# Stick-breaking attention: projection pieces spread over a head's slots by row length

## The chip, the cores and the metric

One Trainium2 chip, all 8 cores. Each core computes 2 of the 16 sequences by itself. The metric is the device time in microseconds of the slowest core.

## What is computed

Two layers, each: RMSNorm modulated by a condition, one input projection, two mixers, SiLU gate, one output projection, residual. The change touches the odd layer's stick-breaking attention alone (8 heads of 128):

```python
def stick_breaking(q, k, v):
    ...
    for i in range(S // SB_QBLOCK):
        q0, q1 = i * SB_QBLOCK, (i + 1) * SB_QBLOCK
        z = jnp.einsum('bthd,bshd->bhts', q[:, q0:q1], k[:, :q1]).astype(jnp.float32) * scale
        ...
        log_1m = jnp.where(strict, jax.nn.log_sigmoid(-z), 0.0)
        after = lax.cumsum(log_1m, axis=3, reverse=True) - log_1m
        w = jnp.where(strict, jnp.exp(log_beta + after), 0.0)
        outs.append(jnp.einsum('bhts,bshd->bthd', w.astype(v.dtype), v[:, :q1]))
```

## The kernel before

The program is written engine by engine, each with its own instruction order, and semaphores between them. Per core: front (norm, transposes), the even layer for both sequences, then for each sequence of the odd layer the linear attention, the first half of the output projection, the stick-breaking attention (`pe_sb`, `dve_sb`, `act_sb`, `pool_sb`, `sp_sb`), and the second half of the output projection.

The attention goes over 8 heads. A head has 16 rows: row k is the block of 128 queries number 15 − k, so row 0 is the longest (2048 keys) and row 15 the shortest (128). What happens to a row, in order:

- TensorE computes the scores in chunks of up to 512 keys (`Z`, L1196, and a mask matmul, L1199), into three banks in turn.
- ScalarE takes a sigmoid of each chunk into a row buffer (`sig`, L1501). There are four row buffers (LEAD = 4), so row k+4 needs row k's buffer free.
- VectorE runs a product scan over the whole row (`scan`, L1826).
- GpSimd subtracts neighbours to get the weights in bf16 (L707), into one of three buffers. This frees the row buffer.
- SyncE's queue transposes the weights by DMA (L452), into one of four buffers.
- TensorE multiplies by v (`Ost`, L1214), one matmul for each block of 128 keys.

The loop is over slots. In slot k TensorE issues the scores of row k+4 and the outputs of row k−3; VectorE scans row k+4. Between these, TensorE does **pieces** of the input projection: q, k and v of the next head and the gate g of this one, each in four parts of 512 positions, 16 pieces a head. A q, k or g piece is 8 matmuls of 512 columns (L1179), a v piece 32 of 128 (L1165). A k piece is copied out of its bank by VectorE (L1818), a q or v piece by ScalarE (L1487), a g piece by ScalarE twice (L1523, L1524); GpSimd then makes the gate (`pool_gate`, L720) and VectorE multiplies four rows' outputs by it (`ysb`, L1834). Before the change each slot holds exactly one piece:

```python
GATE_SLOT = {1: 0, 5: 1, 9: 2, 13: 3}
PIECE_SLOT = {0: ("k", 0), 2: ("k", 1), 3: ("k", 2), 4: ("k", 3), 6: ("q", 3), 7: ("q", 2), 8: ("v", 0), 10: ("v", 1),
              11: ("v", 2), 12: ("v", 3), 14: ("q", 1), 15: ("q", 0)}
```

Pieces use banks 6 and 3 in turn; `sb_bank_wait` has a piece wait until the one before it in its bank is copied. The 12 pieces of head 0 all stand ahead of its first row. GpSimd issues the weight DMAs of head h+1 (L465, four of them, six ring buffers) at the start of head h, and in the last head, ahead of row 5, the load of the output weights (L474). SyncE's queue waits, before it transposes row R, for the subtraction of R and for the outputs of row R−4 (L451).

Of the kernel before, what the change touches and what calls it, by code (L numbers as in the profile page):

```python
# [67 lines left out]
def piece_bank(k):  # L68

    return 6 if k % 2 == 0 else 3  # L70

K_AT = {}
QV_AT = {}
for _k in sorted(PIECE_SLOT):
    _kind, _tg = PIECE_SLOT[_k]
    if _kind == "k":
        K_AT[_tg] = len(K_AT) + 1
    else:
        QV_AT[_kind, _tg] = len(QV_AT) + 1

# [5 lines left out]
class MK:  # L86
# [1045 lines left out]
    def sb_bank_wait(self, e, H, k):  # L1132

        s = self.s
        used = [j for j in range(k % 2, k, 2) if j in GATE_SLOT or H % 8 < 7]
        if used:
            k = used[-1]
        elif H % 8 > 0:
            H, k = H - 1, NR - 2 + k % 2
        else:  # L1140
            return
        if k in GATE_SLOT:
            e.wait_ge(s.a_G, 4 * H + GATE_SLOT[k] + 1)
        else:
            kind, tg = PIECE_SLOT[k]
            if kind == "k":
                e.wait_ge(s.d_pc, 4 * (H + 1) + K_AT[tg])
            else:
                e.wait_ge(s.a_pc, 8 * (H + 1) + QV_AT[kind, tg])

    def pe_piece(self, e, b, hh, kind, tg, pb, slot=None):
# [32 lines left out]
    def pe_sb(self, e, b):  # L1184
# [32 lines left out]

        for n, k in enumerate(sorted(PIECE_SLOT)):
            if n == 4:

                e.wait_ge(s.d_om, 32 * (4 + 2 * b + 1))
            if n >= 7:
                kind, tg = PIECE_SLOT[sorted(PIECE_SLOT)[n - 7]]
                if kind == "k":
                    e.wait_ge(s.d_pc, 4 * 8 * b + K_AT[tg])
                else:
                    e.wait_ge(s.a_pc, 8 * 8 * b + QV_AT[kind, tg])
            for _ in self.pe_piece(e, b, 0, *PIECE_SLOT[k], banks[PRE_BANKS[n % 7]]):
                pass
        e.wait_ge(s.d_pc, 4 * (8 * b + 1))  # L1230
        e.wait_ge(s.a_pc, 8 * (8 * b + 1))
        for k in range(LEAD):
            for c in range(len(CH[k])):
                Z(8 * b, k, c)
        for hh in range(8):
            H = 8 * b + hh
            for k in range(NR):
                R = NR * H + k
                zh, zk = divmod(k + LEAD, NR)
                nz = len(CH[zk]) if hh + zh < 8 else 0  # L1240
                fill = iter(())
                if k in GATE_SLOT:
                    fill = self.pe_piece(e, b, hh, "g", GROUPS[GATE_SLOT[k]], banks[piece_bank(k)], (H, k))
                elif hh + 1 < 8:
                    fill = self.pe_piece(e, b, hh + 1, *PIECE_SLOT[k], banks[piece_bank(k)], (H, k))
                for n in range(4):
                    if n < nz:
                        Z(H + zh, zk, n)
                    if n % 2 == 0:
                        next(fill, None)  # L1250
                    elif R - OLAG >= NR * 8 * b:
                        Ost(R - OLAG, n // 2)
                for _ in fill:
                    pass
# [219 lines left out]
    def act_sb(self, e, b):  # L1474
# [29 lines left out]
        for n, k in enumerate(sorted(PIECE_SLOT)):  # L1504
            kind, tg = PIECE_SLOT[k]
            if kind != "k":
                piece(0, kind, tg, banks[PRE_BANKS[n % 7]])
        for k in range(LEAD):
            for c in range(len(CH[k])):
                sig(8 * b, k, c)  # L1510
        for hh in range(8):
            H = 8 * b + hh
            for k in range(NR):
                zh, zk = divmod(k + LEAD, NR)
                for n in range(len(CH[zk]) if hh + zh < 8 else 0):
                    sig(H + zh, zk, n)
# [398 lines left out]
```

## Time and profile before

| | us |
|---|---|
| median of 3 runs | 2802.89 (2799.44 to 3003.4) |
| the profiled execution's own time | 2800.62 |
| its span, slowest core (core 3) | 2799.0 |
| spans of the 8 cores | 2768.8 to 2799.0 |
| TensorE busy | 2453.4 (88%) |
| VectorE busy | 1685.5 (60%) |
| GpSimd busy | 1143.9 (41%) |
| attention of sequence 0, of 1 | 1431.8 to 1872.4, 2281.7 to about 2720 |

A row of the timeline gives the start, the busy time, the engine and line, output<-input, shape and count, and in brackets how long the engine was idle ahead of it and who ended that. Several equal instructions in a row are one line. PEclk in the windows is the share of full speed that TensorE was granted. Line numbers are those of the kernel before.

### The profile page before, as it was taken

How to read it: one execution, taken by the hardware profiler on the slowest of the kernel's cores; microseconds unless marked ns; L12 is line 12 of the kernel's file. 1: busy time of each engine (PE TensorE's matmuls, PEld its weight loads, DVE VectorE, ACT ScalarE, POOL GpSimd, SP SyncE). 2: the span in 40 equal slices, each digit the busy share in tenths (PEclk: the TensorE clock that was granted, in tenths of full speed). 3: DMA queues.
4: the chain of work that ended last, by engine and by line, in shares of the span. 5: the costliest groups of instructions: out<-in, count | busy, mean ns of one | idle time of the engine just before them, and what ended most of it. 6: DMA issues, size and time to landing. Idle time of an engine off the chain costs nothing.

```text
span 2799.0 us, 53673 instructions; the slowest of 8 cores (2768.8 to 2799.0 us)
## 1 busy us (share of the span) xinstructions
PE 2453.4 (88%) x16080; PEld 1392.8 (50%) x16080; DVE 1685.5 (60%) x2097; ACT 1189.5 (42%) x2495; POOL 1143.9 (41%) x1010
## 2 busy tenths in 40 slices
PE   4688899989899988999898989957999898998976
PEld 2443384444338444555445655634455544565632
DVE  0345662265576237355558788757555558878767
ACT  1532031343204134566325555546566415555543
POOL 2334103412410331233218788761133307878750
PEclk9699999989999999999999999979999998999989
DMA  9951844275193537331367687697431176687766
GB/s 170 191 79 16 193 139 61 41 236 130 16 222 111 74 66 237 61 54 24 74 181 113 104 116 113 94 180 231 114 54 24 31 219 103 109 109 113 108 121 218
DMA packets 511663, 325.01 MB, mean 116 GB/s; under 512 B 377864, under 2 KB 461832, under 8 KB 511390
## 3 DMA queue, kind: packets, MB, share of 16 engines
q1 hardware_dynamic: 334464, 241.33, 33.0%
q0 software_dynamic: 176928, 80.26, 24.2%
q8 instruction: 146, 2.39, 0.4%
q14 instruction: 125, 1.02, 0.1%
HBM read 263.37 MB, written 67.11 MB: 118 GB/s over the span
## 4 chain that ended last, share of the span: by engine, by line
PE 62%; DMA 12%; DVE 8%; issue 8%; ACT 6%; POOL 3%; SPq 1%; DVEq 0%; ACTq 0%; POOLq 0%
PE bank L805 18%; PE bank L1179 11%; PE bank L957 7%; PE bank L1015 4%; PE bank L1165 4%; PE bank L876 4%; PE bank L1214 4%; PE bank L1196 3%; DMA arena<-xs_scratch 3%; DMA arena<-x 2%; DMA wr<-ada_w 2%; DVE tt L1707 1%; PE bank L1002 1%; DVE arena L1826 1%; PE bank L794 1%
## 5 line engine op out<-in xcount | busy, mean ns | idle before, releaser
L1826 DVE TENSOR_TENSOR_SCAN arena<-arena,bank 128x2048 f32<-128x2048 f32 (+15 forms) x256 | 607.8, 2407 | 167.4 <-ACT arena L1501 166.9
L805 PE MATMUL bank<-hT,wr 128*128 128x512 bf16 x3072 | 699.1, 385 | 10.6 <-DMA arena<-pool_w 7.8
L957 PE MATMUL bank<-ow,yT 128*128 128x512 bf16 x2048 | 471.7, 389 | 24.8 <-DVE tt L1707 24.6
L805 PEld LDWEIGHTS bank<-hT,wr 128*128 128x128 bf16 x3072 | 302.9, 99 | 371.3 <-issue 32.9
L1179 PE MATMUL bank<-hT,wr 128*128 128x512 bf16 x1536 | 417.8, 400 | 53.2 <-DVE arena L1818 53.2
L1501 ACT ACTIVATE arena<-bank 128x512 f32<-128x512 f32 (+3 forms) x640 | 323.2, 537 | 267.2 <-POOL xt L707 90.2
L707 POOL TENSOR_TENSOR xt<-arena 128x1536 bf16<-128x1536 f32 (+15 forms) x171 | 342.1, 2002 | 138.8 <-DVE arena L1826 72.4
L957 PEld LDWEIGHTS bank<-ow,yT 128*128 128x128 bf16 x2048 | 202.9, 100 | 275.9 <-issue 61.9
L1196 PE MATMUL bank<-arena 128*128 128x512 bf16 (+3 forms) x640 | 228.6, 369 | 29.5 <-ACT arena L1501 23.1
L1179 PEld LDWEIGHTS bank<-hT,wr 128*128 128x128 bf16 x1536 | 145.3, 102 | 192.6 <-issue 84.7
L707 POOL TENSOR_TENSOR g<-arena 128x1792 bf16<-128x1792 f32 (+7 forms) x85 | 169.3, 1992 | 73.5 <-DVE arena L1826 40.5
L1707 DVE TENSOR_TENSOR tt<-bank,Gb 128x512 f32<-128x512 f32 x256 | 175.3, 685 | 27.2 <-PE bank L957 23.8
L1214 PE MATMUL bank<-ow,arena 128*128 128x128 bf16 x1904 | 178.2, 220 | 0.0
L1214 PEld LDWEIGHTS bank<-ow,arena 128*128 128x128 bf16 x1904 | 137.3, 98 | 73.6 <-issue 3.8
L1487 ACT ACTIVATE arena<-bank 128x512 bf16<-128x512 f32 x128 | 76.2, 596 | 223.7 <-PE bank L1179 157.0
L535 POOL TENSOR_SCALAR arena<-arena,frstd 128x1024 f32<-128x1024 f32 x64 | 73.3, 1152 | 206.2 <-ACT frstd L1311 206.1
L1692 DVE TENSOR_TENSOR tt<-bank,sg 128x512 f32<-128x512 f32 x64 | 44.3, 692 | 185.8 <-ACT sg L1377 185.8
L794 PE MATMUL bank<-ident_f,arena 128*128 128x128 f32 x512 | 81.7, 316 | 82.4 <-ACT hT L1322 60.2
L608 POOL TENSOR_TENSOR yT<-tt,yT 128x512 bf16<-128x512 f32 x64 | 73.7, 1152 | 157.2 <-DVE tt L1692 157.2
L465 POOL DMA_DIRECT2D wr<-even_in_w x40 | 36.0, 904 | 248.9 <-PE bank L876 245.2
L1165 PE MATMUL bank<-wr,hT 128*128 128x128 bf16 x2048 | 132.9, 219 | 0.0
L1592 DVE TENSOR_SCALAR hT<-bank,A,abT 128x128 bf16<-128x128 f32 x256 | 87.0, 403 | 71.3 <-PE bank L794 71.3
(159 smaller groups left out, 3469.1 us busy)
## 6 DMA issues: line engine op xcount, KB each, us to landing
arena<-xs_scratch SPq DMA_DIRECT2D x80, 512.0 KB, 5.9
arena<-x SPq DMA_DIRECT2D x48, 512.0 KB, 7.5
xs_scratch<-xt SPq DMA_DIRECT2D x48, 512.0 KB, 5.8
xs_scratch<-arena SPq DMA_DIRECT2D x48, 512.0 KB, 5.4
xt<-xs_scratch SPq DMA_DIRECT2D x48, 512.0 KB, 5.5
wr<-even_in_w POOLq DMA_DIRECT2D x40, 512.0 KB, 8.6
wr<-odd_in_w POOLq DMA_DIRECT2D x80, 256.0 KB, 6.3
wr<-ada_w POOLq DMA_DIRECT2D x24, 512.0 KB, 17.8
```

Of the source, the lines that this page charges most:

```text
L707: e.tensor_tensor(w[:, 0:L], P[:, S + 1 - L:S + 1], P[:, S - L:S], op=ALU.subtract).then_inc(s.q_w, 1)
L805: mm = e.matmul(pb[:, :], w[:, kc, :], self.hT[:, kc, tg * 512:(tg + 1) * 512], start=(kc == 0), stop=(kc == 7))
L876: mm = e.matmul(pb[:, q * 256:(q + 1) * 256], self.hT[:, kc, i * 128:(i + 1) * 128], self.wring[slot][:, kc, 0:256], start=(kc == 0), stop ...
L957: mm = e.matmul(self.banks[obanks[n % nb]][:, :], self.yT[:, j, i * 128:(i + 1) * 128], self.ow[:, j, dh * 512:(dh + 1) * 512], start=(j = ...
L1015: mm = e.matmul(banks[2][:, t2 * 256:(t2 + 1) * 256], self.hT[:, kc, i * 128:(i + 1) * 128], w[:, kc, 0:256], start=(kc == 0), stop=(kc == 7))
L1165: mm = e.matmul(pb[:, ti * 128:(ti + 1) * 128], self.hT[:, kc, i * 128:(i + 1) * 128], self.wring[sv][:, kc, 0:128], start=(kc == 0), stop ...
L1179: mm = e.matmul(pb[:, :], w[:, kc, :], self.hT[:, kc, tg * 512:(tg + 1) * 512], start=(kc == 0), stop=(kc == 7))
L1196: mm = e.matmul(pb[:, 0:w], self.sqT[p][:, i * 128:(i + 1) * 128], self.skT[p][:, k0:k0 + w], start=True, stop=(c > 0))
L1214: mm = e.matmul(o, self.sv[p][:, j, :], wT[:, j, :], start=(j == 0), stop=(j == i))
L1501: e.activation(self.P[R % LEAD][:, S - L + k0:S - L + k0 + w], banks[ZBANKS[G % 3]][:, 0:w], AF.Sigmoid, scale=-QS).then_inc(s.a_g, 1)
L1707: e.tensor_tensor(tt[:], self.banks[obanks[(2 * m + dh) % len(obanks)]][:, :], Gb[:, dh * 512:(dh + 1) * 512], op=ALU.mult).then_inc(s.d_o ...
L1826: e.tensor_tensor_scan(row, row, bass.AP(one.tensor, one.offset, [[512, 128], [0, L]]), 1.0, op0=ALU.mult, op1=ALU.mult).then_inc(s.d_P, 1)
```

## The change

The pieces get a new table, by slot: `FILL[slot]` lists pieces as (0 for this head or 1 for the next, kind, part). Slots 12 to 15 and 0 hold two pieces each, slots 1 to 6 one, slots 7 to 11 none. Slots now run from −4, so that the last seven pieces of head 0 and the rest of the order follow from the table. Only five pieces (k0 to k3 and q3) stand ahead of the first row. A piece waits for the piece two before it in the whole order (`fill_evacuated`). Within a slot a half piece follows each of the four score chunks, where before it followed the first and the third. On GpSimd the gates stand after rows 3, 8, 14 and 15, and the weights are issued for heads 0 and 1 at the start and for head h+2 ahead of row 8 of head h.

```diff
-GATE_SLOT = {1: 0, 5: 1, 9: 2, 13: 3}
-PRE_BANKS = (0, 1, 4, 6, 2, 3, 5)
+PRE = (("k", 0), ("k", 1), ("k", 2), ("k", 3), ("q", 3))
+PRE_BANKS = (0, 1, 4, 6, 3)
+FILL = {0: ((0, "g", 0), (0, "q", 0)), 1: ((1, "k", 0),), 2: ((1, "k", 1),), 3: ((1, "k", 2),), 4: ((1, "k", 3),),
...
+POOL_GATE = {3: 0, 8: 1, 14: 2, 15: 3}
...
 def pool_sb
-        self.wload(e, ("sqk", b, 0)); self.wload(e, ("svg", b, 0))
+        for hh in range(2):
+            self.wload(e, ("sqk", b, hh)); self.wload(e, ("svg", b, hh))
...
-            if hh + 1 < 8:
-                self.wload(e, ("sqk", b, hh + 1)); self.wload(e, ("svg", b, hh + 1))
             for k in range(NR):
                 R = NR * H + k
+                if hh < 6 and k == 8:
+                    self.wload(e, ("sqk", b, hh + 2)); self.wload(e, ("svg", b, hh + 2))
...
-                gh, gk = (H, k - LEAD) if k >= LEAD else (H - 1, k - LEAD + NR)
-                if gh >= 8 * b and gk in GATE_SLOT:
-                    self.pool_gate(e, 4 * gh + GATE_SLOT[gk])
+                if k in POOL_GATE:
+                    self.pool_gate(e, 4 * H + POOL_GATE[k])
...
 def pe_sb
-        for n, k in enumerate(sorted(PIECE_SLOT)):
+        for n in range(5):
...
+        def fill(slot):
+
+            for n in FILL_AT[slot]:
+                self.fill_evacuated(e, b, n - 2)
+                hh, kind, tg = FILLS[n]
+                yield from self.pe_piece(e, b, hh, kind, GROUPS[tg] if kind == "g" else tg, banks[piece_bank(n)])
+        for slot in range(FIRST, LAST):
+            R = NR * 8 * b + slot
+            zH, zk = divmod(R + LEAD, NR)
+            nz = len(CH[zk]) if slot + LEAD < LAST else 0
+            f = fill(slot)
+            for n in range(4):
+                if n < nz:
+                    Z(zH, zk, n)
+                next(f, None)
+                if n % 2 == 1 and slot >= OLAG:
+                    Ost(R - OLAG, n // 2)
+            for _ in f:
+                pass
```

`act_sb` and `dve_sb` follow the same table: each copies a slot's pieces in the table's order.

How the order of instructions changes, at three places. TensorE at the start of the attention, before (bank<-hT,wr are q, k and g pieces, bank<-wr,hT v pieces, bank<-arena scores, NEGm the mask):

```order
L957 MATMUL bank<-ow,yT 128x512 x256
L1179 MATMUL bank<-hT,wr 128x512 x48
L1165 MATMUL bank<-wr,hT 128x128 x128
L1179 MATMUL bank<-hT,wr 128x512 x16
L1196 MATMUL bank<-arena 128x512
L1199 MATMUL bank<-NEGm,ident_b 128x128
L1196 MATMUL bank<-arena 128x512 x3
```

and after the change:

```order
L966 MATMUL bank<-ow,yT 128x512 x256
L1179 MATMUL bank<-hT,wr 128x512 x40
L1196 MATMUL bank<-arena 128x512
L1199 MATMUL bank<-NEGm,ident_b 128x128
L1196 MATMUL bank<-arena 128x512 x3
L1196 MATMUL bank<-arena 128x384
L1199 MATMUL bank<-NEGm,ident_b 128x128
L1179 MATMUL bank<-hT,wr 128x512 x4
L1196 MATMUL bank<-arena 128x512
```

Of the 192 projection matmuls ahead of the first scores 40 are left; the rest stands between the scores of the rows that follow.

TensorE in the short rows of head 0, before (bank<-ow,arena are outputs):

```order
L1196 MATMUL bank<-arena 128x384
L1199 MATMUL bank<-NEGm,ident_b 128x128
L1179 MATMUL bank<-hT,wr 128x512 x4
L1214 MATMUL bank<-ow,arena 128x128 x5
L1179 MATMUL bank<-hT,wr 128x512 x4
L1214 MATMUL bank<-ow,arena 128x128 x5
L1196 MATMUL bank<-arena 128x256
L1199 MATMUL bank<-NEGm,ident_b 128x128
L1165 MATMUL bank<-wr,hT 128x128 x16
L1214 MATMUL bank<-ow,arena 128x128 x5
```

and after the change:

```order
L1196 MATMUL bank<-arena 128x384
L1199 MATMUL bank<-NEGm,ident_b 128x128
L1214 MATMUL bank<-ow,arena 128x128 x10
L1196 MATMUL bank<-arena 128x256
L1199 MATMUL bank<-NEGm,ident_b 128x128
L1214 MATMUL bank<-ow,arena 128x128 x9
L1196 MATMUL bank<-arena 128x128
L1199 MATMUL bank<-NEGm,ident_b 128x128
L1214 MATMUL bank<-ow,arena 128x128 x8
```

No piece is left between the scores of the short rows.

GpSimd in a head, from its row of 1280 to that of 896 keys, before (tt<-tt,sg is the gate):

```order
L707 TENSOR_TENSOR xt<-arena 128x1280
L707 TENSOR_TENSOR g<-arena 128x1152
L707 TENSOR_TENSOR xt<-arena 128x1024
L707 TENSOR_TENSOR xt<-arena 128x896
L720 TENSOR_TENSOR tt<-tt,sg 128x512
```

and after the change:

```order
L720 TENSOR_TENSOR xt<-arena 128x1280
L720 TENSOR_TENSOR g<-arena 128x1152
L477 DMA wr<-odd_in_w 128x8x128 x4
L720 TENSOR_TENSOR xt<-arena 128x1024
L729 TENSOR_TENSOR tt<-tt,sg 128x512
L720 TENSOR_TENSOR xt<-arena 128x896
```

The four weight DMAs, before the change ahead of the head's row of 2048, now stand between the rows of 1152 and 1024, and the gate comes one row earlier.

## Rows read from the trace of the kernel before

**Rows 1.** windows of the attention stage, core 3; first line names the columns

```profile
core 3: us, PE busy (x) PEld busy (x) DVE busy (x) ACT busy (x) POOL busy (x), PEclk, DMA share, GB/s
1431.76:1457.97 26.21, 23.04 (x201) 13.93 (x199) 5.86 (x10) 8.29 (x14) 3.72 (x8) 1.00 0.53 87
1457.97:1811.34 353.37, 323.39 (x2871) 202.37 (x2871) 294.96 (x167) 193.19 (x388) 276.53 (x162) 0.94 0.72 107
1609.64:1659.97 50.33, 45.86 (x418) 29.04 (x417) 42.29 (x25) 27.94 (x57) 40.23 (x25) 0.97 0.74 111
...
1811.34:1872.40 61.06, 37.83 (x260) 22.23 (x258) 40.69 (x21) 26.14 (x55) 39.90 (x24) 0.77 0.76 137
...
2308.02:2661.30 353.28, 323.00 (x2871) 202.24 (x2871) 294.91 (x167) 193.44 (x388) 277.32 (x163) 0.94 0.73 107
```

**Rows 2.** timeline of VectorE, one head: start us, us, instruction [idle before <-releaser]

```profile
1609.64 12.24 DVE L1826 TENSOR_TENSOR_SCAN arena<-arena,bank 128x2048 f32<-128x2048 f32 x3 [4.96 <-ACT arena L1501]
...
1637.21 2.54 DVE L1826 TENSOR_TENSOR_SCAN arena<-arena,bank 128x1152 f32<-128x1152 f32 x1
...
1652.78 0.69 DVE L1826 TENSOR_TENSOR_SCAN arena<-arena,bank 128x256 f32<-128x256 f32 x1 [1.98 <-ACT arena L1501]
...
1659.97 12.24 DVE L1826 TENSOR_TENSOR_SCAN arena<-arena,bank 128x2048 f32<-128x2048 f32 x3 [4.96 <-ACT arena L1501]
```

**Rows 3.** window of that head's last 2.5 us, same columns as rows 1

```profile
1657.44:1659.96 2.52, 2.52 (x32) 1.87 (x30) 0.00 (x0) 1.85 (x4) 1.12 (x2) 1.00 0.25 53
```

**Rows 4.** timeline of TensorE in that head, its longest wait

```profile
1626.82 1.87 PE L1179 MATMUL bank<-hT,wr 128*128 128x512 bf16 x4 [3.80 <-DVE arena L1818]
```

**Rows 5.** timeline, all engines, at the start of the stage

```profile
1431.76 10.52 PE L1179 MATMUL bank<-hT,wr 128*128 128x512 bf16 x48
...
1442.12 7.31 PE L1165 MATMUL bank<-wr,hT 128*128 128x128 bf16 x128
...
1457.97 15.76 DVE L1826 TENSOR_TENSOR_SCAN arena<-arena,bank 128x2048 f32<-128x2048 f32 x4 [18.35 <-ACT arena L1501]
```

**Rows 6.** timeline of GpSimd, the head's short rows

```profile
1640.02 2.11 POOL L707 TENSOR_TENSOR xt<-arena 128x1152 bf16<-128x1152 f32 x1 [0.91 <-DVE arena L1826]
1642.80 1.89 POOL L707 TENSOR_TENSOR g<-arena 128x1024 bf16<-128x1024 f32 x1 [0.67 <-DVE arena L1826]
1645.67 1.68 POOL L707 TENSOR_TENSOR xt<-arena 128x896 bf16<-128x896 f32 x1 [0.98 <-DMA ow<-xt]
1647.31 1.28 POOL L720 TENSOR_TENSOR tt<-tt,sg 128x512 f32<-128x512 f32 x1
1648.54 1.47 POOL L707 TENSOR_TENSOR xt<-arena 128x768 bf16<-128x768 f32 x1
1649.96 1.26 POOL L707 TENSOR_TENSOR g<-arena 128x640 bf16<-128x640 f32 x1
...
1653.67 1.82 POOL L707 TENSOR_TENSOR xt<-arena 128x512 bf16<-128x512 f32 x2 [2.45 <-DMA ow<-xt]
...
1659.24 3.59 POOL L465 DMA_DIRECT2D wr<-odd_in_w  x4
```

**Rows 7.** waits of SyncE's DMA queue, 1460 to 1830 us: total us, times, longest

```profile
SPq L451 <- PE bank L1214: 110.9, 84, 2.4
```

**Rows 8.** DMA issues 1659.2 to 1665.2: count, median us to landing (weights in flight)

```profile
ow<-xt SPq DMA_TRANSPOSE x2, 5.2
ow<-g SPq DMA_TRANSPOSE x1, 6.6
```

**Rows 9.** DMA issues 1642 to 1647.5 (none in flight), same columns

```profile
ow<-g SPq DMA_TRANSPOSE x1, 3.0
```

**Rows 10.** DMA issues 1834 to 1841, the last head, same columns

```profile
wr<-g SPq DMA_TRANSPOSE x1, 15.8
```

**Rows 11.** timeline of GpSimd in the last head, at its weight load

```profile
1834.17 1.58 POOL L474 DMA_DIRECT2D ow<-odd_out_w  x2
...
1850.31 2.11 POOL L707 TENSOR_TENSOR g<-arena 128x1152 bf16<-128x1152 f32 x1 [8.50 <-DMA wr<-g]
```

More of the change, by code:

```diff
@@ L65, with piece_bank @@
 OLAG = 3
[L68 to L79, printed above, removed]
+def piece_bank(n):
+    return 6 if n % 2 == 0 else 3
+FIRST = -LEAD
+LAST = NR * 8
+FILLS = []
+FILL_AT = {}
+for _s in range(FIRST, LAST):
+    FILL_AT[_s] = []
+    for _dh, _kind, _tg in FILL.get(_s % NR, ()):
+        _hh = _s // NR + _dh
+        if 0 <= _hh < 8:
+            FILL_AT[_s].append(len(FILLS))
+            FILLS.append((_hh, _kind, _tg))
+PIECES = (("k", 0), ("k", 1), ("k", 2), ("k", 3), ("q", 3), ("q", 2), ("v", 0), ("v", 1), ("v", 2), ("v", 3), ("q", 1),
+          ("q", 0))
+K_AT = {0: 1, 1: 2, 2: 3, 3: 4}
+QV_AT = {p: n - 3 for n, p in enumerate(PIECES) if n >= 4}
 class Sems:
@@ L1130, in pe_gla, with fill_evacuated, pe_piece @@
                 gate(j, 1)
-    def sb_bank_wait(self, e, H, k):
+    def fill_evacuated(self, e, b, n):
         s = self.s
[L1135 to L1139, printed above, removed]
-        else:
[L1141 to L1151, printed above, removed]
+        hh, kind, tg = FILLS[n] if n >= 0 else (0, *PRE[n])
+        H = 8 * b + hh
+        if kind == "g":
+            e.wait_ge(s.a_G, 4 * H + tg + 1)
+        elif kind == "k":
+            e.wait_ge(s.d_pc, 4 * H + K_AT[tg])
+        else:
+            e.wait_ge(s.a_pc, 8 * H + QV_AT[kind, tg])
+    def pe_piece(self, e, b, hh, kind, tg, pb):
         s = self.s
-        if slot is not None:
-            self.sb_bank_wait(e, *slot)
         _, sq, nq, _ = self.W[self.at["sqk", b, hh]]
@@ L1230, in pe_sb @@
[L1230 to L1254, printed above, removed]
+            for _ in self.pe_piece(e, b, 0, *PRE[n], banks[PRE_BANKS[n]]):
+                pass
@@ L1502, in sig, with gate @@
                          ).then_inc(s.a_g, 1)
[L1504 to L1516, printed above, removed]
[L1517 to L1526 removed]
+        def gate(H, tg, pb):
+            g = 4 * H + tg
+            e.wait_ge(s.p_sG, g + 1)
+            if g >= 2:
+                e.wait_ge(s.q_sG, g - 1)
+                e.wait_ge(s.d_ysb, g - 1)
+            e.activation(self.sg[g % 2][:], pb[:, :], AF.Sigmoid).then_inc(s.a_sG, 1)
+            e.activation(self.tt[g % 2][:], pb[:, :], AF.Copy).then_inc(s.a_G, 1)
+        piece(0, *PRE[4], banks[PRE_BANKS[4]])
+        for slot in range(FIRST, LAST):
+            zH, zk = divmod(NR * 8 * b + slot + LEAD, NR)
+            if slot + LEAD < LAST:
+                for n in range(len(CH[zk])):
+                    sig(zH, zk, n)
+            for n in FILL_AT[slot]:
+                hh, kind, tg = FILLS[n]
+                if kind == "g":
+                    gate(8 * b + hh, tg, banks[piece_bank(n)])
+                elif kind != "k":
+                    piece(hh, kind, tg, banks[piece_bank(n)])
     def piece_at(self, kind, tg):
[L1530 removed]
+        return PIECES.index((kind, tg)) + 1
     def dve_program(self, e):
```

57 lines of the change are left out of this document (16 added, 41 removed).

## The prediction

> **What bounds the kernel now.** I read four views in this order: windows over the stages, VectorE's timeline of one head, TensorE's and GpSimd's of the same head, and the DMA issues. Look first at the windows [rows 1]. For each sequence the attention has three parts: 26.21 us before the first scan, 353.37 us from there to the start of the eighth head's first scan (seven heads, 50.48 us each), and a last head of 61.06 us. The second sequence's middle part is the same (353.28). In one head of 50.33 us TensorE is busy 45.86 and VectorE 42.29: neither is full, so the question is who waits when.
>
> VectorE's timeline answers it [rows 2]. From the first scan at 1609.64 to the end of the eighth row's (1637.21 + 2.54, less some overlap: 1639.67) it runs without a gap, 30.0 us. In the short rows it waits for ScalarE, which waits for scores: 1.98 us ahead of the 256-wide row, 4.96 ahead of the next head's first. In that last stretch [rows 3] VectorE is busy 0.00 and TensorE all of 2.52 us: pieces stand in front of the scores. In the long rows it is the other way round: TensorE loses 3.80 us waiting for a k piece's copy, which stands behind a scan [rows 4]. The four matmuls after that wait take 1.87 us at a clock that has dropped. So the two engines bound the head in turn, and that is what the change evens out.
>
> **The change part by part.**
>
> *Five pieces ahead of the first row.* TensorE does 48 matmuls in 10.52 us at the start, that is 1.73 us for a piece of 8 (0.216 us a matmul), and four v pieces in 7.31, 1.79 each [rows 5]. In all 12 pieces stand there: 8 × 1.73 + 4 × 1.79 = 21.0 us, ending near 1452.8, and the first scan starts 5.1 us later, at 1457.97 (a copy, four score matmuls, ScalarE's table and four sigmoids). Now 5 pieces: 8.65 us, then the same 5.1: first scan at 1445.5, a gain of 12.5 us. The seven moved pieces (3 × 1.73 + 4 × 1.79 = 12.4 us) lie beside the scans of rows 0 to 4 of the first head. Bounds: 10 (the copies wait for the end of the output stage) to 13.
>
> *The middle of a steady head.* I add up the work of both engines slot by slot. Slots 13, 14, 15 and 0 now hold two pieces each: eight pieces 14.1 us, scores for rows of 15 to 12 blocks 7424 columns with the masks × 0.216/512 = 3.1, outputs 18 matmuls × 0.056 = 1.0, together 18.2 us. VectorE's work from row 0's scan to row 4's is 12.2 + 0.6 + 3.5 = 16.3 us [rows 2]. So it waits 1.9 us there, where it waited for nothing. The 3.80 us wait of TensorE should go, but it was not on VectorE's path in the long rows, so it pays only if the short rows let it.
>
> *The short rows.* Slots 7 to 11 now hold only scores and outputs, 0.5 to 1.0 us each, so the 1.98 and 4.96 us waits lose their cause. What is late next is GpSimd. A sigmoid of row k+4 needs GpSimd's subtraction of row k, since four row buffers are there. And the change puts the four weight issues, 3.59 us now hidden at the head's start [rows 6], between rows 7 and 8, where nothing hides them. From the end of row 7's scan GpSimd runs in a line: row 7 2.11, issues 3.59, row 8 1.89, gate 1.28, row 9 1.68, row 10 1.47, row 11 1.26, row 12 about 1.03 (two rows in 1.82) = 14.3 us. Then row 0 of the next head may be written: four sigmoids, 2.5 us with the hand-over. A head is 30.0 + 1.9 + 14.3 + 2.5 + 0.3 for hand-overs = 49.0 us.
>
> *The transposes.* Row 11's subtraction also waits for the transpose of row 8 (three buffers), and that transpose for outputs of row 4 on TensorE: SyncE's queue spent 110.9 us on such waits [rows 7]. With no weights in flight row 8's transpose lands in 3.0 us [rows 9], just under the 1.28 + 1.68 + 1.47 = 4.4 us that GpSimd needs before row 11. With weights in flight, rows 13 to 15, far shorter, take 5.2 and 6.6 us [rows 8]. The moved issues put the weights' transfers on rows 7 to 10. Bounds: 0 us (it stays under 4.4) to 4.3 us (both row 11 and row 12 wait: 3.0 + 3.6 − 4.4 = 2.2, and as much again). I take 1.8, nearer to the rows with weights in flight. A steady head is then 50.8 us, against 50.48 now: the gain of the evened slots goes into GpSimd's line.
> The Trainium skill (Trainium Kernel Development and Optimization, Key Constraints) says that DMAs of all issuing queues run on the same 16 DMA engines and interleave; the trace agrees (5.2 and 6.6 us beside weights). By a reading in which the queues were separate, the head would be 49.0.
>
> *First, seventh and eighth head.* Head 0 has no older outputs in its first slots: 49.0. In head 6 no weights are issued any more: 49.0 − 3.6 = 45.4, and TensorE's own work in a head is 12 × 1.73 + 4 × 1.79 + 8.2 + 7.6 = 43.7, so I take 46.5. Seven heads: 49.0 + 5 × 50.8 + 46.5 = 349.5, against 353.37: −3.9. In the last head the load of the output weights, which GpSimd issues behind row 4, holds a transpose for 15.8 us [rows 10] and GpSimd for 8.50 [rows 11]; the head ends behind that. GpSimd comes there later, by the 1.9 us above and because row 3's buffer now waits for row 0's transpose, which waits for outputs in slot 15, a long one. Bounds 0 to 6 us, I take +4.
>
> *Edits costed at nothing.* Gates 2 and 3 share slot 12 and GpSimd does them after rows 14 and 15, where it waits for the next head's scans anyway; the bank wait moves to the piece two before, whose copy is then long done, since TensorE is no longer ahead. If that cover is gone, it costs a copy of 0.6 us a head, 10 us in all.
>
> *Sum.* Per sequence −12.5 − 3.9 + 4.0 = −12.4 us, for two −24.8. The profiled execution took 2800.62 us (span 2799.0), so 2775.8; the median of the runs shown is 2.3 above it, so **2778 us**. The ends of all bounds together: −27 and 0 a sequence, 2749 and 2803.
>
> **The rivals.**
>
> *A, TensorE is the bound.* If GpSimd's line does not decide (the issues fall into waits), a head is TensorE's 43.7 plus the 1.9 us: 45.6. Seven heads 319, −34; −34 − 12.5 + 4 = −42.5 a sequence, 2718 us. For it: both engines have room. Against it: GpSimd is busy 40.23 of 50.33 us already and has its 14.3 us line. The Trainium skill (Perfetto Trace Analysis, Optimization Strategy) says that a kernel whose most-contended engine changes over time may gain by interleaving the regimes; by that rule it is this rival that comes out.
>
> *B, quiet transposes.* The weights' transfers do not slow rows 7 to 10: 49.0 us a head, seven heads 49 + 245 + 46.5 = 340.5, so −12.9 − 12.5 + 4 = −21.4 a sequence, 2760 us.
>
> *C, slower than before.* Each transpose of rows 7 to 9 takes some 3.6 us more, and both row 11 and row 12 wait, at the top of the bound and somewhat over: 49.0 + 4.8 = 53.8 us a head. Seven heads 49 + 269 + 46.5 = 364.5, +11.1 − 12.5 + 6 (top of the last head) = +4.6 a sequence, 2812 us. It decides from about 53 us a head on. For it: 6.6 us on a two-block row [rows 8]. Against it: the weights are in flight only some 10 us.
>
> *D, the first row is not earlier.* The last stores of the output stage lie in the row buffers; if they held the first scans, the 12.5 us would be lost: 2803. Against it: only the fourth row's buffer waits for them.
>
> **How the numbers follow.** Forecast 0.62 (range 2760 to 2795), A 0.08, B 0.14, C 0.12, D 0.04. The range that holds 8 in 10 leaves out A and the far side of C: 2750 to 2808. Over 2% (56 us) is about what a measurement of this kernel tells from no change: faster only in A, 0.07 with a part of it under the bound; slower by that only in a worse C, 0.02; within 2% 0.91.
>
> **What would show it.** Right: first scan 12 to 13 us earlier; steady heads between 49.5 and 52 us; in the short rows VectorE waiting for ScalarE, which waits for GpSimd and not for TensorE; GpSimd's four issues between the 1152- and 1024-wide rows with no wait around them; transposes of rows 8 and 9 at 5 to 7 us; the last head 62 to 67 us. Wrong: heads near 46 us (A); transposes of row 8 at 3 us (B); waits of GpSimd for transposes above 4 us a head (C). If a head is shorter and the short rows' waits are gone, the step on GpSimd's line failed.

## The result and the profile after

The changed kernel takes 2946.16 us, the median of 10 runs (2881.55 to 3152.69), the kernel before 2804.36, also of 10 (2791.89 to 3003.4). In some executions of every kernel the cores of one die show a lower granted clock and take some per cent longer, and all times, ratios and numbers of runs from here on leave these out. So counted, the change takes 2889.66 us (five runs) against 2803.49 (eight), a ratio of 1.031 with an interval of 1.028 to 1.033: slower by about 3%, where 2778 us were forecast. The profiled execution took 2878.99 us, its slowest core 2877.4, against 2800.62 and 2799.0 before: 78.4 us more. Of these, 9.7 us lie ahead of the attention: its first piece starts at 1441.49 instead of 1431.76. Line numbers in the rows below are those of the kernel that each row comes from.

Most of these 9.7 us go with the change too. It issues the weights of two heads where the weights of one stood, and they are in flight beside the output projection just ahead of the attention. These are the windows from the first of these issues to the first piece of the attention, for both sequences, columns as in [rows 1]; first the kernel before, core 3, then the changed one, core 7:

```profile
1376.25:1431.76 55.51, 50.75 (x233) 22.34 (x233) 38.22 (x60) 0.00 (x0) 3.60 (x5) 1.00 0.97 272
2227.81:2281.58 53.77, 50.68 (x233) 22.47 (x234) 39.20 (x61) 0.00 (x0) 3.60 (x5) 1.00 0.97 274
```

```profile
1378.70:1441.49 62.79, 53.58 (x232) 22.70 (x233) 37.94 (x59) 0.00 (x0) 7.10 (x9) 0.95 1.03 256
2266.31:2326.22 59.91, 52.49 (x233) 22.81 (x233) 38.53 (x60) 0.00 (x0) 7.10 (x9) 0.97 1.07 269
```

The stretch grows by 7.3 and 6.1 us. Over all eight cores it is 52.5 to 55.6 us before and 57.4 to 62.8 after, and the same growth shows in an experiment below that moves only the loads. The forecast had no term for it. The other 2.4 of the 9.7 us lie within what the cores of one execution differ by there (their first pieces start between 1408.0 and 1433.8 before, 1422.0 and 1441.5 after).

The windows of the attention stage, core 7, cut as [rows 1] were: start, seven heads, one of them, last head, the second sequence's seven heads.

```profile
core 7: us, PE busy (x) PEld busy (x) DVE busy (x) ACT busy (x) POOL busy (x), PEclk, DMA share, GB/s
1441.49:1455.28 13.79, 10.84 (x50) 4.63 (x49) 6.14 (x12) 4.12 (x7) 0.20 (x4) 0.99 0.23 94
1455.28:1847.95 392.67, 333.00 (x2890) 207.52 (x2888) 298.63 (x167) 197.77 (x389) 275.09 (x161) 0.92 0.65 97
1570.01:1628.01 58.00, 48.38 (x419) 30.08 (x417) 42.90 (x24) 28.50 (x57) 40.16 (x24) 0.91 0.66 97
1847.95:1913.30 65.35, 42.27 (x393) 27.61 (x390) 41.30 (x21) 30.57 (x61) 41.06 (x25) 0.86 0.73 129
2340.26:2734.58 394.32, 333.20 (x2890) 207.67 (x2889) 298.72 (x167) 198.01 (x389) 275.47 (x161) 0.92 0.65 96
```

The start gives its 12.4 us (26.21 before, 13.79 now). The seven heads take 39.3 us more (353.37 before) and 41.0 in the second sequence. In the head of 58.00 us the engines do nearly the work that they did in 50.33: VectorE 42.90 (42.29), GpSimd 40.16 (40.23). TensorE's 48.38 is 2.5 more at a granted clock of 0.91 instead of 0.97. So the head is filled with waits, not with work. All eight cores agree: their median steady head is 57.7 to 58.1 us, 50.3 to 50.7 before. In the order of time the heads are 56.7, 58.0, 58.0, 57.8, 56.2, 57.3 and 48.6 us: the seventh, during which no weights are issued any more, takes less than one before (50.3 to 51.0).

VectorE's timeline of that head (start us, us, instruction, idle time before it and its releaser) answers to [rows 2, 3].

```profile
1570.01 4.42 DVE L1812 TENSOR_TENSOR_SCAN arena<-arena,bank 128x2048 f32<-128x2048 f32 x1 [5.91 <-ACT arena L1490]
1575.58 4.15 DVE L1812 TENSOR_TENSOR_SCAN arena<-arena,bank 128x1920 f32<-128x1920 f32 x1 [1.16 <-ACT arena L1490]
1580.72 3.89 DVE L1812 TENSOR_TENSOR_SCAN arena<-arena,bank 128x1792 f32<-128x1792 f32 x1 [0.99 <-ACT arena L1490]
...
1601.54 2.54 DVE L1812 TENSOR_TENSOR_SCAN arena<-arena,bank 128x1152 f32<-128x1152 f32 x1
...
1618.36 0.69 DVE L1812 TENSOR_TENSOR_SCAN arena<-arena,bank 128x256 f32<-128x256 f32 x1 [1.91 <-ACT arena L1490]
...
1621.67 0.42 DVE L1812 TENSOR_TENSOR_SCAN arena<-arena,bank 128x128 f32<-128x128 f32 x1 [2.04 <-ACT arena L1490]
1628.01 4.42 DVE L1812 TENSOR_TENSOR_SCAN arena<-arena,bank 128x2048 f32<-128x2048 f32 x1 [5.92 <-ACT arena L1490]
```

From row 0's scan to the end of row 7's (1604.08) it is 34.1 us, 30.1 before by the same measure; five waits ahead of rows 1 to 5 (1.16, 0.99, 0.59, 0.29, 0.33) make 3.4 of that. The short rows wait longer than before, not less. GpSimd's timeline of the same rows, against [rows 6]:

```profile
1604.35 2.11 POOL L720 TENSOR_TENSOR xt<-arena 128x1152 bf16<-128x1152 f32 x1
1606.40 3.57 POOL L477 DMA_DIRECT2D wr<-odd_in_w  x4
1609.96 1.93 POOL L720 TENSOR_TENSOR xt<-arena 128x1024 bf16<-128x1024 f32 x1
1611.82 1.29 POOL L729 TENSOR_TENSOR tt<-tt,sg 128x512 f32<-128x512 f32 x1
1613.04 1.70 POOL L720 TENSOR_TENSOR g<-arena 128x896 bf16<-128x896 f32 x1
1616.24 1.47 POOL L720 TENSOR_TENSOR xt<-arena 128x768 bf16<-128x768 f32 x1 [1.51 <-DMA ow<-xt]
1619.87 1.25 POOL L720 TENSOR_TENSOR xt<-arena 128x640 bf16<-128x640 f32 x1 [2.16 <-DMA ow<-xt]
1621.08 1.03 POOL L720 TENSOR_TENSOR g<-arena 128x512 bf16<-128x512 f32 x1
```

It is the line of the forecast, instruction by instruction, with two waits in it: row 10 for row 7's transpose and row 11 for row 8's, 3.67 us together. TensorE waits for the same two, as its timeline shows.

```profile
1616.46 1.12 PE L1214 MATMUL bank<-ow,arena 128*128 128x128 bf16 x9 [5.45 <-DMA ow<-xt]
...
1620.09 1.01 PE L1214 MATMUL bank<-ow,arena 128*128 128x128 bf16 x8 [2.30 <-DMA ow<-xt]
1620.89 0.63 PE L1196 MATMUL bank<-arena 128*128 128x512 bf16 x1
...
1621.43 1.91 PE L1179 MATMUL bank<-hT,wr 128*128 128x512 bf16 x4
1623.13 0.63 PE L1196 MATMUL bank<-arena 128*128 128x512 bf16 x1
1623.56 1.91 PE L1179 MATMUL bank<-hT,wr 128*128 128x512 bf16 x4
...
1626.71 0.38 PE L1196 MATMUL bank<-arena 128*128 128x512 bf16 x1
```

The outputs of row 7 (nine matmuls) hold TensorE for 5.45 us, those of row 8 for 2.30. Only behind them stand the next head's first scores, L1196, with a half piece of the gates (L1179) between each two; the first two halves take 1.91 us for four matmuls, the last ones 1.03. The granted clock was 0.50 in the first (that is 1.2 GHz) and 1.00 (2.4 GHz) in the third, after TensorE had stood idle for 5.45 us, worked for about 1.3 and stood idle for 2.30 again:

```profile
1621.43:1623.34 1.91, 1.91 (x7) 0.73 (x6) 0.42 (x1) 0.66 (x2) 1.47 (x2) 0.50 0.42 86
1625.85:1626.70 0.85, 0.85 (x5) 0.39 (x4) 0.00 (x0) 0.54 (x1) 0.00 (x0) 1.00 0.07 19
```

The fourth score matmul starts at 1626.71, and VectorE's scan 1.3 us later.

The DMA issues (count, median us from issue to landing), of 1612 to 1614.2, with weights in flight, and of 1628.5 to 1636, with none:

```profile
ow<-xt SPq DMA_TRANSPOSE x1, 7.7
```

```profile
ow<-xt SPq DMA_TRANSPOSE x2, 2.3
```

The first is row 8's transpose, which took 3.0 us in [rows 9]; over heads 1 to 5 of both sequences the medians are 8.2, 7.5 and 5.5 us for rows 7, 8 and 9. Rows 13 to 15 gave back what they had lost: 2.3 us, where [rows 8] had 5.2 and 6.6. The chain of waits from 1457 to 1840 us (shares by line; it ends where the view cuts it) shows the same. For the kernel before this takes in the seven heads and 29 us of the last one, to which its wr<-g belongs; for the changed one it ends 8 us ahead of the last head. First the kernel before:

```profile
by line: PE bank L1179 37.0%; PE bank L1214 13.2%; PE bank L1165 13.1%; PE bank L1196 12.7%; issue 10.8%; DVE arena L1826 4.4%; DMA wr<-g 4.1%; DVE arena L1818 1.6%; PE bank L1199 1.5%; DVE yT L1834 1.3%; ACT arena L1501 1.2%; POOL xt L707 
```

and then for the changed one:

```profile
by line: PE bank L1179 33.4%; PE bank L1165 10.6%; PE bank L1196 10.6%; issue 8.9%; DMA ow<-xt 8.3%; PE bank L1214 7.9%; DMA ow<-g 5.6%; ACT arena L1476 2.8%; POOL xt L720 2.5%; DVE arena L1812 2.4%; POOL wr L477 1.5%; DVE yT L1820 1.0%; AC
```

Transposes into ow, which the upper line does not name among its larger parts, hold 13.9% of the lower one, 53 of 383 us.

In the last head GpSimd waits 9.15 us for the transpose behind the output weights, where [rows 11] had 8.50, and that transpose lands in 15.2 us, 15.8 in [rows 10].

```profile
1892.05 2.10 POOL L720 TENSOR_TENSOR g<-arena 128x1152 bf16<-128x1152 f32 x1 [9.15 <-DMA wr<-g]
```

The load costs there what it did; the head's other 4 us come ahead of it, 3.4 of them by the end of row 7's scan (31.8 us from row 0's, 28.3 before).

### The profile page after: what moved, and what is told of

Its sections match the earlier page's. It is cut to its first block, busy times and chain, and to the rows that moved or that the text cites. A ratio compares the mean times of both kernels' runs of the same rounds, so it can differ in the third digit from the quotient of the medians.

```text
span 2877.4 us, 53677 instructions; the slowest of 8 cores (2855.3 to 2877.4 us)
## 1 busy us (share of the span) xinstructions
PE 2466.7 (86%) x16080; PEld 1399.3 (49%) x16080; DVE 1692.8 (59%) x2097; ACT 1198.1 (42%) x2495; POOL 1144.5 (40%) x1010
## 4 chain that ended last, share of the span: by engine, by line
PE 55%; DMA 18%; ACT 7%; issue 7%; DVE 7%; POOL 4%; SPq 1%; ACTq 0%; DVEq 0%; POOLq 0%
PE bank L814 18%; PE bank L1179 10%; PE bank L966 5%; PE bank L1024 4%; PE bank L885 4%; PE bank L1165 3%; PE bank L1196 3%; DMA arena<-x 3%; DMA arena<-xs_scratch 2%; DMA ow<-xt 2%; PE bank L1214 2%; DMA wr<-ada_w 2%; DMA xs_scratch<-xt 2%; DMA ow<-g 2%; DMA xs_scratch<-arena 2%
## 5 line engine op out<-in xcount | busy, mean ns | idle before, releaser
L1812 DVE TENSOR_TENSOR_SCAN arena<-arena,bank 128x2048 f32<-128x2048 f32 (+15 forms) x256 | 614.4, 2414 | 232.3 <-ACT arena L1490 232.1
L1490 ACT ACTIVATE arena<-bank 128x512 f32<-128x512 f32 (+3 forms) x640 | 336.6, 537 | 442.0 <-PE bank L1196 207.9
L1179 PE MATMUL bank<-hT,wr 128*128 128x512 bf16 x1536 | 410.5, 396 | 14.6 <-ACT tt L1500 10.2
L1214 PE MATMUL bank<-ow,arena 128*128 128x128 bf16 x1904 | 170.3, 229 | 97.7 <-DMA ow<-xt 57.8
L1179 PEld LDWEIGHTS bank<-hT,wr 128*128 128x128 bf16 x1536 | 148.1, 101 | 193.9 <-issue 56.9
L1196 PE MATMUL bank<-arena 128*128 128x512 bf16 (+3 forms) x640 | 224.9, 361 | 15.9 <-ACT arena L1490 12.4
L1165 PEld LDWEIGHTS bank<-wr,hT 128*128 128x128 bf16 x2048 | 122.9, 98 | 28.3 <-issue 16.9
```

The lines of the kernel that those rows point to most:

```text
L1165: mm = e.matmul(pb[:, ti * 128:(ti + 1) * 128], self.hT[:, kc, i * 128:(i + 1) * 128], self.wring[sv][:, kc, 0:128], start=(kc == 0), stop ...
L1179: mm = e.matmul(pb[:, :], w[:, kc, :], self.hT[:, kc, tg * 512:(tg + 1) * 512], start=(kc == 0), stop=(kc == 7))
L1196: mm = e.matmul(pb[:, 0:w], self.sqT[p][:, i * 128:(i + 1) * 128], self.skT[p][:, k0:k0 + w], start=True, stop=(c > 0))
L1214: mm = e.matmul(o, self.sv[p][:, j, :], wT[:, j, :], start=(j == 0), stop=(j == i))
L1490: e.activation(self.P[R % LEAD][:, S - L + k0:S - L + k0 + w], banks[ZBANKS[G % 3]][:, 0:w], AF.Sigmoid, scale=-QS).then_inc(s.a_g, 1)
L1812: e.tensor_tensor_scan(row, row, bass.AP(one.tensor, one.offset, [[512, 128], [0, L]]), 1.0, op0=ALU.mult, op1=ALU.mult).then_inc(s.d_P, 1)
```

## The experiments

Theory W: the four weight loads, moved between rows 7 and 8, slow the transposes of rows 7 to 9, and these hold GpSimd and TensorE in the short rows. Rivals: the even spread of the pieces costs the time by itself (two pieces beside a long row); GpSimd's 3.6 us of issuing costs it, not the transfers; or what the start gains is lost again in head 0. "Heads" are the times from one row 0's scan to the next; unless said otherwise, medians of their steady ones, on each run's slowest core. All experiments but the one on the kernel before start from the changed kernel.

**Weights ahead of row 0.** The whole change, with the loads issued where the next head's first row starts.

```diff
-                if hh < 6 and k == 8:
+                if hh < 6 and k == 0:
```

> The changed kernel with one edit: the four weight DMAs of head h+2 are issued ahead of row 0 of head h, not ahead of row 8. Theory W (the place of the weights is the cause: their transfers slow the transposes of rows 7 to 9, 8.2, 7.5 and 5.6 us in the changed kernel, and GpSimd's 3.6 us of issues stand in its busiest line): these transposes land in 3.2, 3.0 and 2.9 us again, a steady head falls from 58.0 to 47 to 49 us, six heads and two sequences give 108 to 132 us back: 2750 to 2775 us. Rival P (the table of pieces is the cause: two pieces a slot between the scores of the long rows and long slots ahead of the transposes): a head stays at 55 us or more, 2845 us or more.

2785.8 us (four runs), ratio 0.991 (0.988 to 0.995), where the change as it stands had 1.031; still above the range written for it. The heads are 48.4, rows 7 to 9 land in 3.4, 3.1 and 2.9 us. The window of one head, core 0, and VectorE's first scan behind it:

```profile
1548.99:1597.37 48.38, 44.85 (x412) 28.44 (x417) 42.46 (x25) 28.26 (x57) 40.21 (x24) 1.00 0.76 116
```

```profile
1597.37 4.42 DVE L1812 TENSOR_TENSOR_SCAN arena<-arena,bank 128x2048 f32<-128x2048 f32 x1 [2.57 <-ACT arena L1490]
```

One line takes 9.4 us off a head, with the same pieces in the same slots: the 5.92 us wait is 2.57, the waits for transposes in GpSimd's short rows are 0.3 us each or gone, and the granted clock is 1.00. The seventh heads, with no loads in flight, take the same 48.4 us as the others: at row 0 the loads cost nothing. The reason is not that the longest row's transpose is proof against them. From the timelines of GpSimd and of SyncE's queue, core 0, in the head whose first scan starts at 1548.97:

```profile
1552.73 3.58 POOL L477 DMA_DIRECT2D wr<-odd_in_w  x4
1554.77 6.21 SPq L464 DMA_TRANSPOSE ow<-xt  x2
1564.88 1.71 SPq L464 DMA_TRANSPOSE ow<-g  x1
```

The last of the four loads has landed at 1563.15, and row 0's transpose (1564.88) is issued only behind that. Beside the loads are the transposes of rows 14 and 15 of the head before (1554.77 and 1559.85), which take 5.8 and 3.6 us instead of 2.3 and 2.2, and the head does not get longer by them. What is left too long is the last head (67.0 and 63.7 us, 60.5 and 56.1 before).

**The same issues at row 8, in the kernel before.** Its pieces stay as they were. As in the change, the loads of heads 0 and 1 both stand ahead of the attention.

```diff
-        self.wload(e, ("sqk", b, 0)); self.wload(e, ("svg", b, 0))
+        for hh in range(2):
+            self.wload(e, ("sqk", b, hh)); self.wload(e, ("svg", b, hh))
...
-            if hh + 1 < 8:
-                self.wload(e, ("sqk", b, hh + 1)); self.wload(e, ("svg", b, hh + 1))
             for k in range(NR):
+                if hh < 6 and k == 8:
+                    self.wload(e, ("sqk", b, hh + 2)); self.wload(e, ("svg", b, hh + 2))
```

> The kernel before, its table of pieces and its 12 pieces ahead untouched, with the weight DMAs of head h+2 issued ahead of row 8 of head h. Theory W: transposes of rows 7 to 9 at 5 to 8 us; a head of 50.5 us becomes 53 to 57 us, 30 to 75 us in all: 2835 to 2880 us. Rival P: the weights' place costs nothing where pieces keep TensorE late anyway: 2795 to 2812 us, heads of 50 to 51 us.

2847.2 us (four runs), ratio 1.013 (1.010 to 1.016). Rows 7 to 9 land in 8.1, 8.3 and 8.1 us, and the steady heads are 51.3 to 54.8 instead of 50.3 to 51.0. In the second sequence all of them lie below the 53 us that theory W had. Seven heads take 17.0 and 6.7 us more than before; a good part of the rest lies in the stretch ahead of the attention (56.4 to 65.1 us over the cores, 52.5 to 55.6 before), though only the place of the loads is changed. GpSimd's two rows behind the load, core 3:

```profile
1626.39 1.47 POOL L708 TENSOR_TENSOR xt<-arena 128x768 bf16<-128x768 f32 x1 [1.25 <-DMA ow<-xt]
1630.79 1.25 POOL L708 TENSOR_TENSOR xt<-arena 128x640 bf16<-128x640 f32 x1 [2.93 <-DMA ow<-xt]
```

So the moved loads make the old order slower too, by 1 to 4.5 us a head; with the new order of pieces they cost 9.4. The likely reason, argued and not shown by a run: there the pieces that could fill TensorE's wait are gone from slots 7 to 11, and two gates stand in slot 12, right behind it.

**Small transfers.** The change stays, but the DMAs of heads 2 to 7 move one of eight blocks, so that the kernel leaves out most of these weights.

```diff
-            e.dma_start(out=self.wring[slot][:, :, o:o + k], in_=src.rearrange("(k p) f -> p k f", p=128)
-                        ).then_inc(self.s.wr[slot], 16)
+            if name[0] in ("sqk", "svg") and name[2] > 1:
+                e.dma_start(out=self.wring[slot][:, 0:1, o:o + k],
+                            in_=src.rearrange("(k p) f -> p k f", p=128)[:, 0:1, :]).then_inc(self.s.wr[slot], 16)
+            else:
...
```

> The changed kernel, where the weight DMAs of heads 2 to 7 move an eighth (128 of the 1024 rows of each; those heads compute with old weights). It tells the two halves of theory W apart. Transfers (a): row 8's transpose lands in 3.0 to 3.5 us though the four issues still stand ahead of row 8, and a head falls to 50 to 52 us, 2795 to 2815 us. Issues on GpSimd (b): if their 3.6 us stay and a head stays at 55 us or more, it is GpSimd's line. Rival P: 58 us a head as in the changed kernel.

2808.2 us (one run, so there is no ratio, only the trace). The heads are 51.0 us and row 8's transpose lands in 3.1: 6.8 of the 9.4 us go, while the issues stay, in 2.18 us for four instead of 3.57. TensorE's waits for the transposes of rows 6 to 8 are then these, core 7, against 5.45 and 2.30 above:

```profile
1597.81 0.72 PE L1218 MATMUL bank<-ow,arena 128*128 128x128 bf16 x10 [0.75 <-DMA ow<-g]
1600.09 0.66 PE L1218 MATMUL bank<-ow,arena 128*128 128x128 bf16 x9 [1.39 <-DMA ow<-xt]
1601.24 0.98 PE L1218 MATMUL bank<-ow,arena 128*128 128x128 bf16 x8 [0.38 <-DMA ow<-xt]
```

The steps from 57.8 (the change) to 51.0 (transfers small) to 48.4 (issues at row 0) part the cost: 6.8 us for the data moved, in which the 1.4 us of shorter issues are contained, and 2.6 for what is left of issuing there.

**Twelve pieces ahead again.** The start as before, the rest as changed. The lists of the start and the fill table change; its core:

```diff
-PRE = (("k", 0), ("k", 1), ("k", 2), ("k", 3), ("q", 3))
-PRE_BANKS = (0, 1, 4, 6, 3)
+PRE = (("k", 0), ("k", 1), ("k", 2), ("k", 3), ("q", 3), ("q", 2), ("v", 0), ("v", 1), ("v", 2), ("v", 3), ("q", 1),
+       ("q", 0))
+PRE_BANKS = (0, 1, 4, 6, 2, 3, 5, 0, 1, 4, 6, 2)
```

> The changed kernel with all 12 pieces of head 0 ahead of its first row again, the rest of its table unchanged. If the part of the change at the start is worth what was forecast: the first scan 12 to 13 us later after the first projection matmul (26 us as before), steady heads the same 58 us, 2878 + 25 = 2900 to 2906 us. Rival: what the start gives comes back in the first head's double slots: 2875 to 2885 us, with a first head longer by as much.

2913.28 us (one run), slower still, and 7 us above the range; head 0 is 54.2 us instead of 56.7 (54.5 instead of 56.5 in the second sequence), the steady ones stay at 58. Of the start's 12.4 us head 0 gives back 2.0 to 2.5.

**The same on top of the weights at row 0.**

> Weights issued ahead of row 0, and all 12 pieces of head 0 ahead of its first row. What the start is worth without the weights' loss: e4 showed 12.5 us lost at the start and 2.5 won back in the first head, so 10 us a sequence: 2806 us against 2786. Rival: without the weights' loss the seven moved pieces find less room, then 5 us a sequence or less: 2796 us or less.

2805.3 us (seven runs), ratio 0.998 (0.997 to 1.000). Against the version with five pieces (2785.8) the shorter start is worth about 20 us, 10 a sequence, as expected. With it undone and the loads at row 0, what is left of the change makes no difference to the time, but only because gains and losses cancel: seven heads take 334.7 and 338.7 us (353.4 and 353.3 before), the last heads 65.9 and 63.2 (60.5 and 56.1 before), and the stretch ahead of each attention is longer as in the change.

**Half pieces.** In the change, half a piece goes behind each of a row's four score matmuls; here only behind the first and third, the rest behind the last.

```diff
-                next(f, None)
+                if n % 2 == 0:
+                    next(f, None)
```

> The changed kernel, in which a half piece follows the first and the third score chunk of a slot as before the change, and what is left of a slot's pieces follows its last chunk. Theory T (the head's end is TensorE's line from the outputs of row 8 through slot 12, three half pieces between the chunks of row 0, two of them at half the clock): one half piece less ahead of row 0's last chunk, 1 to 2 us a head: heads of 56 to 57 us against 57.8, VectorE's wait ahead of row 0 from 5.9 to 4 to 5 us, 2860 to 2872 us. Rival: GpSimd's line releases row 0 (its buffers free late), then nothing changes: 57.8 us.

2843.78 us (one run), less than was expected: heads of 54.9, 3 us shorter. VectorE's waits behind rows 0 and 1 and ahead of row 0, core 4:

```profile
1522.89 4.15 DVE L1813 TENSOR_TENSOR_SCAN arena<-arena,bank 128x1920 f32<-128x1920 f32 x1 [0.26 <-ACT arena L1491]
1527.89 3.89 DVE L1813 TENSOR_TENSOR_SCAN arena<-arena,bank 128x1792 f32<-128x1792 f32 x1 [0.84 <-ACT arena L1491]
...
1573.28 4.42 DVE L1813 TENSOR_TENSOR_SCAN arena<-arena,bank 128x2048 f32<-128x2048 f32 x1 [4.51 <-ACT arena L1491]
```

The waits in the long rows are 1.9 us in all (with 0.82 ahead of a k piece's copy) instead of 3.4, the last one 4.51 instead of 5.92: pieces between a row's scores delay its sigmoids, in both places.

**Both edits**, weights at row 0 and half pieces.

> Weights issued ahead of row 0 (48.4 us a head) and half pieces after the first and the third chunk. With the transposes quick, what is left of VectorE's waits is for scores behind pieces: theory T gives 0.5 to 1.5 us a head, 14 heads, 2770 to 2780 us against 2786. Rival: 48.4 us is set by TensorE's total work (43.7 us and what its waits add), then less than 3 us in all.

2756.6 us (three runs), ratio 0.981 (0.978 to 0.984): faster than both kernels. That is 29 us less than with the loads at row 0 alone, more than the forecast (6 to 16) and than the rival (under 3). The heads are 46.9 to 48.1, median 47.3; seven of them take 10.0 and 10.3 us less than there, about 1.5 a head, and the last heads are 3.0 and 5.1 us shorter (64.0 and 58.6). One head, core 5:

```profile
1563.15:1610.10 46.95, 44.52 (x418) 28.55 (x417) 42.40 (x24) 28.10 (x57) 40.23 (x24) 1.00 0.78 120
```

TensorE is now busy for 44.52 of 46.95 us, VectorE for 42.40. The head is 1.3 us above the 45.6 of rival A; that TensorE alone bounds it is not shown.

**Rows 4 and 12 for the loads.** As the first experiment, with `k == 4` and `k == 12`.

> The changed kernel with the weight DMAs ahead of row 4. Their transfers then meet the transposes of rows 3 to 6, 3.5 to 4.1 us when quiet, in the long rows, where the next use is several long slots away. Theory W: a head between 48.4 (row 0) and 57.8 (row 8), 50 to 53 us, 2800 to 2835 us. Rival (only the place in GpSimd's line counts, and row 4 is in front of the same line): 55 us or more.

2847.3 us (one run); heads of 54 to 56.6, where theory W had 50 to 53 and the rival 55 or more. But the rival's reason, the place in GpSimd's line alone, is not what the trace shows: the transposes of rows 3 to 5 land in 10.0, 9.7 and 8.7 us. The DMA issues behind the loads, 1587 to 1590.5, core 0:

```profile
wr<-odd_in_w POOLq DMA_DIRECT2D x4, 256.0 KB, 11.0
ow<-xt SPq DMA_TRANSPOSE x1, 7.2
ow<-g SPq DMA_TRANSPOSE x1, 11.2
```

Beside a long row's transpose both take longer than at row 8, loads (11.0, there 7.5) and transposes. The expectation took the next use to be far off. It is three rows off, for GpSimd's buffers: the rows of 1280 and 1152 keys wait for the transposes of those of 1664 and 1536.

```profile
1600.19 2.32 POOL L720 TENSOR_TENSOR g<-arena 128x1280 bf16<-128x1280 f32 x1 [3.79 <-DMA ow<-g]
1606.41 3.96 POOL L720 TENSOR_TENSOR xt<-arena 128x1152 bf16<-128x1152 f32 x2 [3.90 <-DMA ow<-xt]
```

> The changed kernel with the weight DMAs ahead of row 12. The transposes of rows 11 to 14 are short, but they are the last of GpSimd's line ahead of the next head's first row, and the 3.6 us of issues stand in front of row 12, which frees row 0's buffer. By the line of the prediction (issues at full price, 3.6 us, transposes of short rows held by 2 to 4 us): 51 to 54 us a head, 2805 to 2840 us. Rival: as bad as row 8, 57 us or more, 2870 us.

2827.22 us (one run), within the range, as are the heads of 51.5 to 53.8; the transposes of rows 11 to 13 land in 6.0, 6.9 and 4.2 us. So the place decides: 48.4 us a head at row 0, 55 at row 4, 57.8 at row 8, 52.6 at row 12. At row 0 the transposes of the longest rows take no longer than in the change itself (row 0's 4.3 us), since the loads have landed by then.

**The last head.** Would later or earlier output weights shorten it? With the weights at row 0, behind row 8 instead of row 4 (`hh == 7 and k == 9`):

> Weights of the next heads ahead of row 0, the load of the output weights in the last head ahead of row 9, not row 5. In e1 the last head takes 67.0 and 63.7 us to its last transpose, before the change 60.5 and 56.1. Theory L (the load holds two transposes of 12 to 15 us wherever it starts, and behind row 9 the remaining rows' transposes are short and the work behind them small): last head 58 to 63 us, 2774 to 2782 us. Rival: the load then ends later than the attention and the output stage waits for it, 2790 us or more.

2790.07 us (five runs), ratio 0.995 (0.991 to 0.998), last head 68.9 and 66.0 us: 2 us longer, not shorter. And in the best version, behind row 2 (`k == 3`):

> e6 with the load of the output weights in the last head ahead of row 3, not row 5. The load behind row 9 (e8) made the last head longer (68.9 and 66.0 us against 67.0 and 63.7), so an earlier one should leave more room behind it: last head 60 to 63 and 55 to 58 us where e6 had 64.0 and 58.6, 2752 to 2758 us. Rival: it holds two long rows' transposes instead (rows 3 and 4), which VectorE then waits for in the long rows: last head no shorter, 2758 us or more.

2753.42 and 2759.26 us; last head 63.5 and 58.5, where it was 64.0 and 58.6. That is no difference. So neither place makes the last head shorter. 3.4 us of its growth are there by the end of its row 7's scan (2.0 with both edits); where the rest comes from stays open.

## Why the prediction was wrong

*The start* was right: 12.4 us for 12.5, and 10 a sequence with head 0's part. Rival D is out.

A steady head has three parts: from row 0's scan to the end of row 7's, from there to the end of GpSimd's row 12, and from there to the next head's first scan. One head of each run (us):

| | to row 7's end | to GpSimd's row 12 | to the next scan | head |
|---|---|---|---|---|
| forecast | 31.9 | 16.1 | 2.8 | 50.8 |
| the change | 34.1 | 18.0 | 5.9 | 58.0 |
| half pieces | 32.4 | 18.4 | 4.2 | 55.0 |
| small transfers | 34.1 | 13.7 | 3.2 | 51.0 |
| weights ahead of row 0 | 34.1 | 12.0 | 2.3 | 48.4 |

*The middle of a steady head* was said to have 1.9 us of waits for VectorE. It has 3.4, and the span is 34.1 us for 31.9. The sum counted columns per slot, as if a row's scores came first; in the code half a piece stands behind each score matmul, and where half pieces stand only behind the first and third, with the rest behind the last, these waits are the 1.9 of the forecast. It is mis-sized by 2.2 us, 1.5 of them these waits.

*The short rows* were right in their mechanism: GpSimd's line decides, with the issues in it, at the durations written down. *The transposes* were the first failure. The term of 1.8 us measured 3.67 in this head, 3.1 to 4.1 in the others. It had row 11 and at worst row 12 waiting; it is rows 10 and 11, since row 7's transpose is slow too. The bounds held it, but the value was taken from rows 13 to 15 with weights in flight, 5.2 and 6.6 us. Those are short rows beside part of the load; rows of 8 and 9 blocks right behind four fresh loads take 7.5 and 8.2.

*"Four sigmoids, 2.5 us"* was the second, and the larger. From GpSimd's row 12 to the next head's scan it was 5.9 us for 2.8. The step took the scores to be ready when GpSimd was. But TensorE is in order too: the outputs of rows 7 and 8 wait for the same late transposes, behind them come the scores of the next head, and between these the gates of slot 12. Those had been *costed at nothing*, with GpSimd's part of them in view and not TensorE's, and after the wait the first halves ran at 1.91 us for 1.03. The table shows that the step's own price was good: where the transposes are quick (weights ahead of row 0), it takes 2.3 us. With half a piece less between the scores it is 4.2. Together 2.2 + 1.9 + 3.1 = 7.2 us, the difference between 58.0 and 50.8.

*The seventh head* was forecast at 46.5 and took 48.6, which the 1.5 us of the middle explain for the most part. *The last head* was forecast at +4 with a bound of 6. To its last transpose's landing it took 65.4 and 63.3 us where it had taken 60.5 and 56.1: +4.9 and +7.2, the second outside the bound.

*Ahead of the attention* the forecast had no term. The loads of head 1, which the change issues there, go with 6 to 7 us a sequence more; no run undid this alone.

*The sum.* A sequence: −12.4, +39.3 and +4.9 (first), −12.4, +41.0 and +7.2 (second); together +67.6, with the 9.7 us ahead of the stage 77.3 of the 78.4. Forecast were −12.5, −3.9, +4.0. The forecast's upper end was also added up wrongly: with each term at its upper bound (−10, heads of 53.3 us, +6) it gives +4.6 a sequence, 2812 us, and not 0 and 2803.

*The rivals.* Rival C named the slow transposes and the side, at 53.8 us a head and 2812 us. That the side came out is in part luck: it gave GpSimd's waits 4.8 us, more than the 3.1 to 4.1 measured, and its own sign, waits above 4 us a head, was mostly not seen. The missing 4 us a head are TensorE's line and the long rows, which it did not price either. The 48.4 us with the loads at row 0 lie near rival B's 49.0 by chance, since B still had 3.6 us of issues in the line. Nearest to B's own case are the small transfers, and there the head is 51.0.

The Trainium skill (Perfetto Trace Analysis, Optimization Strategy) says that where the most-contended engine changes over time, interleaving the regimes may improve performance. The trace agrees only in part: the change as it stands has a ratio of 1.031, and 0.981 comes out once the loads stand ahead of row 0 and half pieces follow the first and third score matmul alone, with the rest behind the last. Rival A had 2718 us for this case, and the runs give 2756.6.

The Trainium skill (Trainium Kernel Development and Optimization, Key Constraints) says that DMAs of all issuing queues run on the same 16 DMA engines and interleave. The trace agrees: row 8's transpose lands in 3.1 us with no load in flight (the loads at row 0) and in 7.5 with four.

Open: where the last head's growth beyond its long rows comes from, and how much of the longer stretch ahead of the attention the loads of head 1 cause.
